# The extra big pass of a mixture-of-experts stage, moved from behind the eighth big pass to behind the ninth

### What does this kernel compute?

```python
def moe_sublayer(h, w_router, router_bias, w_experts_gate_up, w_experts_down,
                 w_shared_gate_up, w_shared_down):
    ...
    _, eidx = lax.top_k(jnp.where(emask, biased, -jnp.inf), TOP_K)      # 8 of 64 experts
    ...
    def expert_chunk(args):
        tc, cc = args
        gu = jnp.einsum('cd,edf->cef', tc, w_experts_gate_up)           # d = 1024, f = 512
        act = jax.nn.silu(gu[..., :EXPERT_DIM]) * gu[..., EXPERT_DIM:] * cc[..., None]
        return jnp.einsum('cef,efd->cd', act, w_experts_down)           # f = 256, d = 1024
```

### What was edited?

`EXTRA` goes from 8 to 9. The extra big pass, and the load of its down matrix, now stand behind the ninth big pass (g = 8) instead of the eighth (g = 7), on every engine. One more trio pass and one more big pass are written out instead of run by the loop. The smallest allowed number of trios rises by one, which changes nothing with these inputs (13 trios). Each pass does the same work on the same data. The order is, before: big 7, extra, trio 7, big 8, trio 8; after: big 7, trio 7, big 8, extra, trio 8.

```diff
--- before.py
+++ after.py
@@ -46,7 +46,7 @@
     T_CAND, T_EXP, T_START = 2, 2 + CAND, 2 + 2 * CAND
     ABSENT = 4096.0
     OPEN = 6
-    EXTRA = OPEN + 2
+    EXTRA = OPEN + 3
     GU, DN = KD * 2 * F, KF * D
     SLOTW = GU + DN
     NBUF = 5
@@ -299,7 +299,7 @@
             return n_trio + 1 + g if s == MID else n_trio * 2 + 1 + 2 * g + SMALL.index(s)
 
         def last_trio(engine):
-            return engine.value_load(tab[0:1, 0:1], min_val=OPEN + 3, max_val=29)
+            return engine.value_load(tab[0:1, 0:1], min_val=OPEN + 4, max_val=29)
 
         def window_of(engine, j):
             return engine.value_load(tab[0:1, bass.ds(j + T_START, 1)], min_val=0, max_val=SLOTS)
@@ -439,6 +439,8 @@
             load_trio(OPEN, load_shared)
             load_big(OPEN + 1, OPEN + 1, OPEN + 1)
             load_trio(OPEN + 1)
+            load_big(OPEN + 2, OPEN + 2, OPEN + 2)
+            load_trio(OPEN + 2)
             load_extra_dn()
             load_big(EXTRA, EXTRA, EXTRA + 1)
             with sp.Fori(EXTRA, last) as g:
@@ -530,7 +532,7 @@
             link(pool.tensor_scalar(ntc, ntc, WHOLE, -WHOLE, ALU.add, ALU.add))
             link(pool.tensor_scalar(na, many[:, 2:3], 0.5, -0.25, ALU.mult, ALU.add))
             link(pool.tensor_scalar(na, na, WHOLE, -WHOLE, ALU.add, ALU.add))
-            link(pool.tensor_scalar(other, many[:, 1:2], -1.0, float(OPEN + 4), ALU.add, ALU.max))
+            link(pool.tensor_scalar(other, many[:, 1:2], -1.0, float(OPEN + 5), ALU.add, ALU.max))
             link(pool.tensor_scalar(ntc, ntc, na, other, ALU.max, ALU.max))
             link(pool.tensor_scalar(na, ntc, -1.0, None, ALU.add))
             pool.tensor_scalar(c1, ntc, 1.0, None, ALU.add)
@@ -796,13 +798,15 @@
                 next_input()
                 outputs(i)
 
-            def extra_input():
+            def padded_input():
                 a.wait_ge(pad_ready, 1)
-                big_input(n_trio)
-
-            big_pass(OPEN * 2 + 2, OPEN + 1, extra_input)
-            big_pass(OPEN * 2 + 3, EXTRA, lambda: trio_input(OPEN + 1))
-            trio_pass(OPEN * 2 + 4, OPEN + 1, lambda: big_input(EXTRA))
+                trio_input(OPEN + 1)
+
+            big_pass(OPEN * 2 + 2, OPEN + 1, padded_input)
+            trio_pass(OPEN * 2 + 3, OPEN + 1, lambda: big_input(OPEN + 2))
+            big_pass(OPEN * 2 + 4, OPEN + 2, lambda: big_input(n_trio))
+            big_pass(OPEN * 2 + 5, EXTRA, lambda: trio_input(OPEN + 2))
+            trio_pass(OPEN * 2 + 6, OPEN + 2, lambda: big_input(EXTRA))
             with a.Fori(EXTRA, last) as g:
                 big_pass(g * 2 + 1, g + 1, lambda: trio_input(g))
                 trio_pass(g * 2 + 2, g, lambda: big_input(g + 1))
@@ -1280,9 +1284,11 @@
             big_pass(OPEN * 2, OPEN, lambda: trio_si(OPEN))
             shared_gated()
             trio_pass(OPEN * 2 + 1, OPEN, lambda: big_si(OPEN + 1))
-            big_pass(OPEN * 2 + 2, OPEN + 1, lambda: big_si(n_trio))
-            big_pass(OPEN * 2 + 3, EXTRA, lambda: trio_si(OPEN + 1))
-            trio_pass(OPEN * 2 + 4, OPEN + 1, lambda: big_si(EXTRA))
+            big_pass(OPEN * 2 + 2, OPEN + 1, lambda: trio_si(OPEN + 1))
+            trio_pass(OPEN * 2 + 3, OPEN + 1, lambda: big_si(OPEN + 2))
+            big_pass(OPEN * 2 + 4, OPEN + 2, lambda: big_si(n_trio))
+            big_pass(OPEN * 2 + 5, EXTRA, lambda: trio_si(OPEN + 2))
+            trio_pass(OPEN * 2 + 6, OPEN + 2, lambda: big_si(EXTRA))
             with v.Fori(EXTRA, last) as g:
                 big_pass(g * 2 + 1, g + 1, lambda: trio_si(g))
                 trio_pass(g * 2 + 2, g, lambda: big_si(g + 1))
@@ -1809,8 +1815,10 @@
             big(OPEN * 2, OPEN, OPEN)
             trio(OPEN * 2 + 1, OPEN, shared=0)
             big(OPEN * 2 + 2, OPEN + 1, OPEN + 1, shared=1)
-            big(OPEN * 2 + 3, EXTRA)
-            trio(OPEN * 2 + 4, OPEN + 1)
+            trio(OPEN * 2 + 3, OPEN + 1)
+            big(OPEN * 2 + 4, OPEN + 2, OPEN + 2)
+            big(OPEN * 2 + 5, EXTRA)
+            trio(OPEN * 2 + 6, OPEN + 2)
             with pe.Fori(EXTRA, last) as g:
                 big(g * 2 + 1, g + 1, g)
                 trio(g * 2 + 2, g)
```

### What did one profiled run look like?

How to read it: one execution, slowest core, us unless ns; L and a number is a source line. 1 busy time by engine, 2 the same in 40 slices (tenths; PEclk the granted TensorE clock), 3 DMA queues, 4 the chain that set the end, 5 groups by cost and what they waited for, 6 DMA issues and landing times.

```text
span 679.9 us, 10313 instructions
## 1 busy us (share of the span) xinstructions
PE 657.3 (97%) x3485; PEld 380.8 (56%) x3485; DVE 340.0 (50%) x751; ACT 167.1 (25%) x312; POOL 31.0 (5%) x65
## 2 busy tenths in 40 slices
PE   7999999999999999999999999999999999989896
PEld 7677865888877469545444444544344434434342
DVE  2248977998448666653434343333523343333334
ACT  3020133212140142122222232232212222222221
POOL 5302010000000101000000000000000000000000
PEclk9999999999999999999999999999999999999899
DMA  8999998133423303999999999999998999999993
GB/s 314 408 400 350 407 355 325 49 110 109 160 100 124 123 3 113 429 425 424 425 429 424 428 425 427 426 428 423 426 426 311 421 425 428 428 428 428 427 424 156
DMA packets 50799, 225.90 MB, mean 332 GB/s; under 512 B 4352, under 2 KB 4384, under 8 KB 31302
## 3 DMA queue, kind: packets, MB, share of 16 engines
q1 hardware_dynamic: 49176, 224.44, 81.1%
q10 hardware_dynamic: 1582, 0.94, 0.5%
HBM read 224.31 MB, written 1.05 MB: 331 GB/s over the span
## 4 chain that ended last, share of the span: by engine, by line
PE 84%; DMA 10%; DVE 3%; ACT 1%; issue 1%; ACTq 0%; SPq 0%; DVEq 0%
PE bank L1366 14%; PE bank L1780 14%; PE bank L1757 12%; PE bank L1686 6%; DMA raw<-n_w_experts_gate_up_dram 6%; PE bank L1766 6%; PE bank L1802 5%; PE bank L1663 5%; PE bank L1523 4%; PE bank L1563 4%; DMA ring<-in_w_in_dram 2%; PE bank L1416 2%; DMA work<-in_k_norm_g_dram 1%; PE bank L1335 1%; PE bank L1652 1%; PE bank L1717 1%
## 5 line engine op out<-in xcount | busy, mean ns | idle before, releaser
L1366 PE MATMUL bank<-work,ring 128*128 128x256 f32 x512 | 115.6, 381 | 2.3 <-DMA ring<-in_w_in_dram 1.4
L1366 PEld LDWEIGHTS bank<-work,ring 128*128 128x128 f32 x512 | 95.6, 190 | 19.6 <-issue 6.8
L1780 PE MATMUL bank<-raw,hT 128*32 128x512 f32 x832 | 93.5, 602 | 6.1 <-DMA raw<-n_w_experts_gate_up_dram 6.1
L1757 PE MATMUL bank<-raw,hT 128*128 128x512 f32 x208 | 92.5, 598 | 0.3 <-issue 0.3
L1757 PEld LDWEIGHTS bank<-raw,hT 128*128 128x128 f32 x208 | 38.6, 190 | 52.7 <-issue 52.6
L1780 PEld LDWEIGHTS bank<-raw,hT 128*32 128x32 f32 x832 | 26.5, 111 | 70.9 <-issue 70.9
L1214 DVE TENSOR_TENSOR sg<-sg,bank 128x256 f32<-128x256 f32 x27 | 11.4, 421 | 109.1 <-ACT sg L751 109.1
L1686 PE MATMUL bank<-y,ST 128*128 128x512 f32 x216 | 64.4, 422 | 1.5 <-DVE y L1230 1.5
L761 ACT ACTIVATE y<-bank 128x512 fp32r<-128x512 f32 x54 | 32.3, 598 | 106.1 <-DVE bank L1226 105.3
L1200 DVE TENSOR_SCALAR SI<-iota,place,wt 128x32 f32<-128x32 f32 (+2 forms) x106 | 28.7, 314 | 55.3 <-issue 55.3
L935 DVE SCALAR_TENSOR_TENSOR work<-work,convc 128x256 f32<-128x256 f32 x120 | 51.0, 495 | 0.1
(11 more groups left out here) (316 smaller groups left out, 637.6 us busy)
## 6 DMA issues: line engine op xcount, KB each, us to landing
raw<-n_w_experts_gate_up_dram SPq DMA_DIRECT2D x96, 1024.0 KB, 16.1
raw<-in_w_experts_down_dram SPq DMA_DIRECT2D x50, 1024.0 KB, 16.8
ring<-in_w_ada_dram SPq DMA_DIRECT2D x12, 2048.0 KB, 17.0
ring<-in_w_in_dram SPq DMA_DIRECT2D x8, 2048.0 KB, 14.5
raw<-n_w_experts_gate_up_dram SPq DMA_DIRECT2D x4, 2048.0 KB, 13.1
ring<-in_w_out_dram SPq DMA_DIRECT2D x2, 2048.0 KB, 7.6
raw<-in_w_experts_down_dram SPq DMA_DIRECT2D x6, 512.0 KB, 17.1
ring<-in_w_in_dram SPq DMA_DIRECT2D x2, 1024.0 KB, 17.4
```

The lines of the kernel that those rows point to most:

```text
L1366: ins = mm(b[:, at:at + SEQ], w[:, k, m * PART:(m + 1) * PART], h1T[:, k, :], start=(k == 0), stop=(k == KD - 1))
L1757: ins = mm(psU[:, :], hT[:, k, :], wg[:, k, :], start=(k == 0), stop=(k == KD - 1))
L1780: ins = mm(psU[c:c + 32, :], hT[:, k, c:c + 32], w_gu(s)[:, k, :], start=(k == 0), stop=(k == KD - 1))
```

### How long did it take before?

| what | before |
|---|---|
| time, median of 3 (lowest, highest) | 680.1 us (679.8, 681.36) |
| the profiled execution's own time | 681.73 us |
| its span | 679.9 us |
| TensorE matmul busy | 657.3 us (97%) |
| VectorE, ScalarE busy | 340.0 us (50%), 167.1 us (25%) |
| DMA in the stretch 534 to 560 us | 425 GB/s, share 1.01 |
| DMA in the stretch 560 to 586 us | 428 GB/s, share 1.01 |
| TensorE: start of one big pass to the start of the next, a trio pass between | 533.89 to 560.07 us |
| start of the eighth big pass (g = 7) | 491.43 us |
| issue of a gate/up or down transfer to its landing (440 to 640 us) | median 16.8 us, at most 23.9 us |

### Faster or slower?

The edit hardly moved the run time (+0.26%).

The change made the kernel a little slower: 682.38 us (679.59 to 684.72, 20 runs) against 680.11 us (679.6 to 681.84, 20 runs), a ratio of 1.0026 with a 95% interval of 1.0016 to 1.0037 (an estimate over all the runs; the two medians alone give 1.0033). The profiled execution took 681.15 us, with a span of 679.1 us against 679.9 before. It is one of the quicker runs of the changed kernel, as that of before (681.73 us) is one of the slower runs of the old one, so the two spans alone would mislead.

What follows compares the result with a forecast made beforehand. The prediction took the DMA engines as the late stage's limit, 29.5 us per pair against TensorE's 26.2 us. Closing the DMA gap gave 680.1 - 4.5 = 675.6 us, range 674.0 to 678.5.

Steps and rivals of the forecast that it cites:

- the term that closed the gap: Late stage: extra pass one pair later leaves at most 0.5 us of DMA gap; later weights land 4 to 4.8 us earlier.
- The 3.3 us that the prediction gave the queue: Late stage: one pair later TensorE's lead is 3.3 us smaller and the queue of loads holds that much more.
- the danger: Mid-stage: trio 7's weights or the extra pass's down matrix 2 to 3 us late, TensorE idles, about 682 us; slower: 0.05.
- The depth of the queue: At the moved extra pass: queue drains 29.5 us later, the issue comes 26.2 us later, about 1.5 us before it is empty.
- the 680.5 expected: Forecast for the run with TensorE kept busy: down matmuls 3.6 us, gap about 4.2 us, time about 680.5 us.
- The old gap: Around the extra pass before the change: DMA engines run dry, three stretches losing 4.8 us together against 427 GB/s.
- the 4.5 us forecast: Whole kernel: the gain subtracted from 680.1 us, as later weights that TensorE waits for land earlier.
- The term of at most 0.5 us of remaining gap: Late stage after the move: at most 0.5 us of the 4.8 us DMA loss was to remain.

Runs made afterwards that it cites:

- the second: The changed kernel measured again with no edit, beside the kernel before on one chip: 681.48 us, ratio 1.0017 (0.9996 to 1.0038).

### Why was the prediction wrong?

The prediction said 675.6 us: moving the extra big pass one pair later would close the gap in the DMA traffic, since the queue of loads holds about 3.3 us more by then, and TensorE would not wait in mid-stage. It gave 5 in 100 to a slower kernel, and named as the way there that the extra pass's down matrix is late by 2 to 3 us, with 682 us. That way is what happened; the kernel took 682.38 us, 681.48 us when it was measured again.

**What failed: the term that closed the gap.** The deeper queue was counted as a gain alone. The extra pass's down matrix can't be issued before the big slot is free, so it stands at the end of that same queue. Before the change it was issued at 508.7 us, took 8.2 us and landed 0.3 us ahead of its matmuls; there was no room for anything more. After the change it took 11.0 us and came 2.3 us after TensorE was ready for it. The 3.3 us that the prediction gave the queue are nearly this difference (2.8 us), used for one effect and forgotten for the other. The sum had no term for the time to landing of this load, although it named the danger.

**What that did to the gap.** The prediction let the next load, the down matrix behind the extra pass, be issued 26.2 us later than before, at 547.2 us, and left at most 0.5 us of gap. It waits for the end of the extra pass's down matmuls, which came 2.5 us late for the wait and 1.8 us late for the fallen clock (5.37 instead of 3.60 us): it was issued at 551.65 us. The DMA engines moved 25 GB/s from 550 to 551 us and nothing from 551 to 552. The depth of the queue was judged about right: it was to run empty at 548.5 us, 1.3 us behind the issue by the prediction's own figures and not the 1.5 it wrote, and the rate had fallen to 279 GB/s by 548 to 549 us. What came late was the issue. The loss of DMA time between 508 and 560 us (bytes not moved, against 427 GB/s) became 6.1 us instead of 5.0, where it should have all but vanished.

**The main cause, by experiment.** The expected gain was lost because that one matrix of 1,024 KB came too late. With nothing changed but its load, issued 30 us earlier into a buffer that was free, the changed kernel took 678.67 us, a ratio of 0.9963 (0.9946 to 0.998) to the kernel before (681.25 us on that chip), and the loss of DMA time fell to 1.7 us. With the passes in the old order and the same matrix issued behind two more loads, so that it took 13.0 us to land instead of 8.2, the kernel took 688.44 us and the loss was 11.2 us. Beside the kernel before, the start of the last trio that waited for weights moved by +0.8 us in the changed kernel, -3.3 with the early load and +6.4 with the held-back one; the loss of DMA time moved by +1.1, -3.3 and +6.2 us. So in these runs the end follows the DMA time lost. It does so only roughly: with the matrix late but TensorE kept busy through the wait the loss was 0.4 us less than in the kernel before, and that trio started 0.4 us later; why is open.

**Why slower and not the same.** The six runs of the changed kernel with a mean clock of 1.0 took 679.5 to 680.3 us, as the quicker runs of the kernel before do. Without a fall the loss of DMA time would be about 6.1 - 1.8 = 4.3 us, much like the 5.0 of before (4.6 were measured with TensorE kept busy). The runs with lower mean clocks took up to 684.7 us, about 1.5 us more for each step of some 0.003, and 24 of 30 had a lower one. That this second part is the clock is read from the runs' clocks; it is not isolated, since TensorE kept busy through the wait gave 681.68 us and not the 680.5 expected. The kernel before has falls, too: in its profile the trio behind the last wait took 8.60 us instead of 7.07, and its runs lie in two groups about 1.5 us apart, with one mean clock of 0.997 for both. So the difference of the medians also hangs on how many runs of the kernel before fell into which group, and how much of it is the change's own is not settled; it was 2.3 us in the first comparison and 0.2 us in the second.

**What held.** The stage is bound by the DMA engines. Trio 7, which now starts 12.8 us earlier, did find its weights: the last of them, issued at 483.1 us, took 23.6 us and landed at 506.7 us, and the trio began at 507.95 us without a wait. The old gap did close. And the extra pass does stand better one pair later if its down matrix is there: of the 4.5 us forecast, 3.1 us came back in the spans (679.9 to 676.8 us, both with a slow last trio of 8.60 and 8.77 us) and 2.6 us in the medians (681.25 to 678.67). The term of at most 0.5 us of remaining gap was too small even then, if the gap is reckoned from the bytes as the prediction did: 1.7 us were measured.

### What carries over to other kernels?

Where a stage is bound by the DMA engines, it pays to move a pass with little to load to a place with a deeper queue only if the little that it loads doesn't stand at the end of that queue. So follow that load by itself, from the event that frees its buffer through the queue ahead of it to the matmul that needs it. Here the deeper queue was to give the engines 3.3 us and made the one late load take 2.8 us longer. And a wait of TensorE can cost even where there is slack later, when the next load is released by the work behind it: count first the DMA time that goes unused, not the wait.

### What did the runs show of the hardware?

After a wait of 2.51 us TensorE's clock was granted at 0.50 (1.2 GHz) for over two microseconds, and the eight matmuls behind it took 5.37 us instead of 3.60; after a wait of 2.46 us, in the same run, a trio's gate/up took its usual 7.07 us. The last trio that waited took 8.60 us behind a wait of 3.21 us in the kernel before and 7.08 us behind one of 3.20 us with TensorE kept busy earlier on. So here waits of nearly one length did or did not bring a fall, and identical runs of this kernel spread over 5 us (679.5 to 684.7) where those of the kernel before spread over 2.9. The Trainium skill ("TensorE: Matmul & The Clock Gate", "What's actually happening") says of a kernel's start that the number of matmuls ahead of the faster clock is run-variable. No run here shows that for the start; the falls in the late stage do vary from run to run.

In the one profile with added work the fall behind the wait stayed away: with 2.74 us of matmuls put into the wait, the stretch around it had its clock at 1.00 and the following matmuls took 3.70 us. That bought nothing in the median (681.68 against 681.48 us without it), and eight of its ten runs still had a mean clock below 1.0.
